# A hybrid SSD/conformer decoder step: column-grouped norm sums with a joining matmul, and a new order of units in the conformer projection

**Trace summary.** One profiled execution on the slowest core, in us unless ns is written; L12 is line 12 of the kernel. 1 busy time (PEld: TensorE's weight loads), 2 busy tenths in 40 slices (PEclk: granted clock), 3 DMA queues, 4 the chain that ended last, 5 costly groups with the idle time before them and its releaser, 6 DMA issues.

```text
span 2278.6 us, 32129 instructions
## 1 busy us (share of the span) xinstructions
PE 2050.6 (90%) x12559; PEld 1524.5 (67%) x12559; DVE 659.9 (29%) x1577; ACT 260.6 (11%) x604; POOL 274.5 (12%) x478
## 2 busy tenths in 40 slices
PE   7599999999999999999999999999977787777873
PEld 3177777767777777777777766777656565655651
DVE  3246466761300223323323323110221111111114
ACT  1100000010300100111112120000040000000002
POOL 1005051341000000011111100000001111111110
PEclk9799999999999999998868779999978999999996
DMA  9974545556365344263322426564477999999994
GB/s 377 379 238 159 181 161 173 169 203 203 112 219 185 119 139 147 74 192 114 98 86 86 132 96 222 184 190 148 171 314 292 414 406 409 399 400 389 407 380 170
DMA packets 242822, 509.14 MB, mean 223 GB/s; under 512 B 18327, under 2 KB 208979, under 8 KB 212467
## 3 DMA queue, kind: packets, MB, share of 16 engines
q1 hardware_dynamic: 232813, 496.06, 60.1%
q0 software_dynamic: 9904, 11.66, 1.5%
HBM read 500.01 MB, written 33.48 MB: 234 GB/s over the span
## 4 chain that ended last, share of the span: by engine, by line
PE 75%; DMA 19%; DVE 2%; ACT 1%; issue 1%; SPq 1%; POOL 0%; DVEq 0%; POOLq 0%; ACTq 0%
PE bank L1153 41%; DMA ring<-in_w_exp_up 10%; PE bank L1346 6%; PE bank L1161 5%; PE bank L1544 4%; DMA ring<-in_w_exp_gate 4%; DMA ring<-in_w_ada 4%; PE bank L1568 3%; PE bank L1172 2%; PE bank L1376 2%; PE bank L1190 1%; PE bank L1362 1%; PE bank L1338 1%; PE bank L1332 1%; PE bank L1529 1%
## 5 line engine op out<-in xcount | busy, mean ns | idle before, releaser
L1153 PE MATMUL bank<-hT,ring 128*128 128x288 f32 x2304 | 566.2, 409 | 3.1 <-DVE hT L1665 3.1
L1153 PEld LDWEIGHTS bank<-hT,ring 128*128 128x128 f32 x2304 | 439.4, 191 | 132.2 <-issue 11.0
L1153 PE MATMUL bank<-work,ring 128*128 128x288 f32 x1536 | 376.7, 407 | 5.9 <-DVEq L1931 5.0
L1153 PEld LDWEIGHTS bank<-work,ring 128*128 128x128 f32 x1536 | 291.0, 190 | 94.6 <-issue 7.7
L1544 PE MATMUL bank<-work 128*64 128x128 f32 x2048 | 132.3, 293 | 55.4 <-issue 36.2
L1544 PEld LDWEIGHTS bank<-work 128*64 128x64 f32 x2048 | 125.6, 149 | 71.6 <-issue 48.7
L1544 PE MATMUL bank<-ring,work 128*64 128x128 f32 x2048 | 127.7, 288 | 49.1 <-DMA ring<-in_w_exp_gate 34.9
L1544 PEld LDWEIGHTS bank<-ring,work 128*64 128x64 f32 x2048 | 121.1, 145 | 65.2 <-issue 48.1
L1346 PE MATMUL bank<-hT,ring 128*128 128x288 f32 x512 | 136.2, 427 | 0.0
L1726 DVE SCALAR_TENSOR_TENSOR rs<-work,vcol,rs 128x256 f32<-128x256 f32 x232 | 133.4, 575 | 0.0
L1726 DVE SCALAR_TENSOR_TENSOR stat<-work,vcol,stat 128x256 f32<-128x256 f32 x232 | 128.0, 552 | 0.0
(11 more groups left out here) (343 smaller groups left out, 1648.6 us busy)
## 6 DMA issues: line engine op xcount, KB each, us to landing
ring<-in_w_in SPq DMA_DIRECT2D x52, 2048.0 KB, 8.4
ring<-in_w_ada SPq DMA_DIRECT2D x48, 2048.0 KB, 12.6
ring<-in_w_exp_down SPq DMA_DIRECT2D x32, 2048.0 KB, 13.6
work<-in_w_exp_gate SPq DMA_DIRECT2D x16, 2048.0 KB, 17.5
work<-in_w_exp_up SPq DMA_DIRECT2D x16, 2048.0 KB, 22.9
ring<-in_w_exp_gate SPq DMA_DIRECT2D x16, 2048.0 KB, 18.3
ring<-in_w_exp_up SPq DMA_DIRECT2D x16, 2048.0 KB, 23.2
ring<-in_w_conf_out SPq DMA_DIRECT2D x8, 2048.0 KB, 10.5
```

What stands on the lines that cost most here:

```text
L1153: mm = nc.tensor.matmul(bank[b][:, 0:T], ring[:, s, kk, j * P:(j + 1) * P], rhs[:, kk], start=(kk == 0), stop=(kk == KC - 1))
```

**Old kernel.**

| what | value |
|---|---|
| time, median of 3 runs | 2274.07 us (2264.82 to 2275.19) |
| the profiled execution: its own time, its span | 2280.44 us, 2278.6 us |
| PE busy | 2050.6 us (90% of the span) |
| DVE, ACT, POOL busy | 659.9, 260.6, 274.5 us |
| chain that ended last: PE, DMA | 75%, 19% |
| ones matmuls on the chunks of `work` and `hT` (two passes each), busy | 32.0 us x128, 8.1 us x32 |
| dt projection, 96 passes, in the chain | 12.42 us |
| one modulation unit "a" on PE, 16 passes, in the chain | 1.83 us |
| issue to landing of 2 MB, median: `w_in`, `w_conf_out` | 8.4 us, 10.5 us |
| POOL multiplication of 128x1024 in the scan | 1.89 us |

**Computes.**

```python
h = _rmsnorm(x, norm_mix_g) * (1 + sc1) + sh1
z, xbc, dt_raw, glu_in, gate_ssd, gate_conf = _split(h @ w_in, IN_SPLITS)
...
dt = jax.nn.softplus(dt_raw + ssd_dt_bias)            # 32 heads
y, s_last = _ssd(xs, dt, a, bm, cm, ssm0)             # chunked scan, 4 groups
y = y + ssd_d * xs
y = y.reshape(bsz, t, G, K * P) * jax.nn.silu(z)
y = _rmsnorm(y, ssd_norm_g.reshape(G, K * P))         # per group of 512 channels
ssd_branch = y.reshape(bsz, t, SSD_INNER) @ w_ssd_out
u = u_a * jax.nn.sigmoid(u_g)
v, cconv_new = _causal_dwconv(u, cconv0, conf_conv_w, conf_conv_b)
v = jax.nn.silu(_layernorm(v, conf_ln_g, conf_ln_b))  # over 2048 channels
conf_branch = v @ w_conf_out
mixed = (sigmoid(gate_ssd) * ssd_branch + sigmoid(gate_conf) * conf_branch) @ w_o
x = x + g1 * mixed
# then: RMSNorm, modulation, router, 32 experts, final RMSNorm
```

**Modification.**

- The LayerNorm's two sums: chunk c goes to column group c % 4 (32 columns of ones, output partitions 32g to 32g+31), VectorE copies the four partial sums out of PSUM, and one matmul with all ones joins them (the divisor becomes 32 D).
- The dt projection: the weights are the stationary operand, 32 heads in each of the four column groups, over all 288 tokens; ScalarE copies the result out, and three small matmuls with a selector (`headsum`) add the groups and turn the tokens to the partitions. The join of the sum of squares stands between the two.
- The group norm: group q is summed in column group q. GpSimd squares the first three groups after the scan's last gate projection, ScalarE only the last. Mean, root and reciprocal are done once for all groups in one tile; four matmuls of one row spread them to 128 partitions before unit 3, and VectorE multiplies from PSUM.
- The conformer projection's twelve units go from `pappappappap` to `aaaapppppppp`.

```diff
@@ -51,12 +51,12 @@
-MIXED = "pappappappap"
+CO_UNITS = "aaaapppppppp"
 SO_UNITS = "aaaappappappapap"
 WOVEN = "ppca" * 8
-PHASES = [("ada", 1, "a" * 16), ("glu", 1, WOVEN), ("z1", 1, "papapapa"), ("co", 1, MIXED), ("xbc", 3, "pppp"), ("z2", 1, "pppp"), ("gs", 2, "pppp"), ("so", 1, SO_UNITS),
+PHASES = [("ada", 1, "a" * 16), ("glu", 1, WOVEN), ("z1", 1, "papapapa"), ("co", 1, CO_UNITS), ("xbc", 3, "pppp"), ("z2", 1, "pppp"), ("gs", 2, "pppp"), ("so", 1, SO_UNITS),
           ("wo", 1, "pppppppp"), ("rt", 1, "aaaaaaaa")]
 AROWS, ACOLS = 2, 2048
 SEG = KC // AROWS
...
@@ -293,7 +293,9 @@
         squares = [hflat[:, 512:512 + D], hflat[:, 512 + D:512 + 2 * D], hflat[:, 0:512]]
         sp_abs, sp_e, sp_u, sp_ln, sp_d, sp_z, sp_m = [carve(TMP + KC * T + KC * H + 96 * n, 3, H) for n in range(7)]
-        grs = carve(TMP + 4096, G, T)
+        grs = carve(TMP + 4096, T)
+        dtp = carve(TMP + 5792, T)
+        headsum = carve(TMP + 6400, H)
         bank = [ctx.enter_context(nc.psum_tensor(f"bank{b}", [P, 512], F32)) for b in range(8)]
...
@@ -732,6 +734,12 @@
                     gp.tensor_tensor(s0[:, par], s0[:, par], bc(dec, P), ALU.mult).then_inc(S["scaled"], 1)
+            gp.wait_ge(bank_ready[4], use("ssd", 4, KC - 1))
+            for q in range(G - 1):
+                gp.wait_ge(S["y_done"], 4 * (q + 1))
+                z_ = zb[:, 4 * q:4 * q + 4]
+                gp.tensor_tensor(hT[:, 4 * q:4 * q + 4], z_, z_, ALU.mult).then_inc(S["gsq_pool"], 1)
+
             gp.wait_ge(S["merged"], KC)
             gp.wait_ge(bank_ready[3], use("wo", 3, 3))
             for par in range(2):
@@ -896,6 +904,12 @@
                     square(vb, sq_ln, ("centred", 1))
             walk("z1", None, z1_unit)
+            ac.wait_ge(S["conv_ready"], 1)
+            ac.wait_ge(bank_ready[6], use("dt", 6))
+            act.mark(ac.activation(dtp, bank[6][:, 0:T], ACT.Copy))
+            act.wait(ac)
+            ac.sem_inc(bank_free[6], 1)
+            ac.sem_inc(S["dt_rows"], 1)
             root(2)
             for c in range(KC):
                 if c % 4 == 0:
@@ -986,11 +1000,9 @@
                                   ACT.Copy).then_inc(bank_free[4], 1)
             ac.wait_ge(S["y_done"], KC)
-            for q in range(4):
-                ac.activation(hT[:, 4 * q:4 * q + 4], zb[:, 4 * q:4 * q + 4], ACT.Square).then_inc(S["gsq_ready"], 1)
-            for q in range(4):
-                ac.wait_ge(S["gmean_ready"], q + 1)
-                ac.activation(grs[:, q], grs[:, q], ACT.Sqrt).then_inc(S["groot_ready"], 1)
+            ac.activation(hT[:, KC - 4:], zb[:, KC - 4:], ACT.Square).then_inc(S["gsq_ready"], 1)
+            ac.wait_ge(S["gmean_ready"], 1)
+            ac.activation(grs, grs, ACT.Sqrt).then_inc(S["groot_ready"], 1)
             ac.wait_ge(S["part_zero"], 2)
             def gate_sigmoid(u):
@@ -1190,6 +1202,22 @@
                     mm = nc.tensor.matmul(bank[b][:, 0:T], ones[:], src[:, c], start=(n == 0), stop=(n == len(chunks) - 1))
                 mm.then_inc(bank_ready[b], 1)
+            def part_sum(name, src, b, squares=None):
+
+                fill(name, b)
+                for c in range(KC):
+                    if squares is not None and c % 4 == 0:
+                        pe.wait_ge(S["squares_ready"], squares + c // 4 + 1)
+                    g = c % 4
+                    mm = nc.tensor.matmul(bank[b][32 * g:32 * g + 32, 0:T], ones[:, 0:32], src[:, c], start=(c < 4),
+                                          stop=(c >= KC - 4))
+                mm.then_inc(bank_ready[b], 1)
+
+            def join_sum(name, b):
+
+                fill(name, b, 1)
+                nc.tensor.matmul(bank[b][:, 0:T], ones[:], stat[:], start=True, stop=True).then_inc(bank_ready[b], 1)
+
             pe.wait_ge(S["consts_ready"], 1)
             pe.wait_ge(S["c_loaded"], 32)
             fill("c", 4)
@@ -1249,17 +1277,24 @@
                 if u == 6:
                     pe.wait_ge(S["conv_ready"], 1)
                     pe.wait_ge(S["vsamp_ready"], 1)
-                    ones_sum("ln", vb, 6, range(KC))
+                    part_sum("ln", vb, 6)
+                    join_sum("ln", 6)
             project("z1", hT, before=conv_sums)
-            ones_sum("lnsq", sq_ln, 5, range(KC), squares=4)
+            part_sum("lnsq", sq_ln, 5, squares=4)
             pe.wait_ge(S["wdt_loaded"], 16)
             fill("dt", 6)
+            for k in range(KC):
+                g = k % 4
+                mm = nc.tensor.matmul(bank[6][H * g:H * (g + 1), 0:T], wdt[:, k], hT[:, k], start=(k < 4), stop=(k >= KC - 4))
+            mm.then_inc(bank_ready[6], 1)
+            join_sum("lnsq", 5)
+            pe.wait_ge(S["dt_rows"], 1)
+            pe.wait_ge(S["headsum_ready"], 1)
+            fill("dt", 6, 1)
             for q, (t0, rows) in enumerate(TOK):
-                for k in range(KC):
-                    mm = nc.tensor.matmul(bank[6][0:rows, H * q:H * (q + 1)], hT[:, k, t0:t0 + rows], wdt[:, k],
-                                          start=(k == 0), stop=(k == KC - 1))
+                mm = nc.tensor.matmul(bank[6][0:rows, H * q:H * (q + 1)], dtp[:, t0:t0 + rows], headsum, start=True, stop=True)
             mm.then_inc(bank_ready[6], 1)
             project("co", vb, rhs_ready=[("vb_free", lambda q: 4 * q)])
@@ -1380,9 +1415,23 @@
             def group_sums(u):
                 if u == 1:
+                    fill("gn", 5)
+                    for k in range(4):
+                        for q in range(G - 1):
+                            pe.wait_ge(S["gsq_pool"], q + 1)
+                            nc.tensor.matmul(bank[5][32 * q:32 * q + 32, 0:T], ones[:, 0:32], hT[:, 4 * q + k],
+                                             start=(k == 0), stop=(k == 3))
+                    pe.wait_ge(S["gsq_ready"], 1)
+                    for k in range(4):
+                        mm = nc.tensor.matmul(bank[5][32 * (G - 1):, 0:T], ones[:, 0:32], hT[:, 4 * (G - 1) + k],
+                                              start=(k == 0), stop=(k == 3))
+                    mm.then_inc(bank_ready[5], 1)
+                if u == 3:
+                    pe.wait_ge(S["grs_ready"], 1)
                     for q in range(G):
-                        pe.wait_ge(S["gsq_ready"], q + 1)
-                        ones_sum("gn", hT, q, range(4 * q, 4 * q + 4))
+                        fill("gn", q)
+                        nc.tensor.matmul(bank[q][:, 0:T], ones[32 * q:32 * q + 1, :], grs[32 * q:32 * q + 1], start=True,
+                                         stop=True).then_inc(bank_ready[q], 1)
             project("so", zb, before=group_sums, rhs_ready=[("y_ready", lambda q: q)])
             pe.wait_ge(S["merged"], KC)
@@ -1639,9 +1688,14 @@
             take("vec", 6)
             ve.tensor_copy(vcol[:, 512:896], bank[6][:, 0:384]).then_inc(bank_free[6], 1)
-            def inv_rms(name, b, n, width):
+            def part_row(name, b):
                 take(name, b)
+                ve.tensor_copy(stat[:], bank[b][:, 0:T]).then_inc(bank_free[b], 1)
+
+            def inv_rms(name, b, n, width, k=0):
+
+                take(name, b, k)
                 ve.tensor_scalar(stat[:], bank[b][:, 0:T], 1.0 / width, EPS, ALU.mult, ALU.add).then_inc(S["mean_ready"], 1)
                 ve.wait_ge(S["root_ready"], n)
                 ve.sem_inc(bank_free[b], 1)
@@ -1729,8 +1783,9 @@
             dve.wait(ve)
             ve.sem_inc(S["conv_ready"], 1)
-            take("ln", 6)
-            dve.link(ve, ve.tensor_scalar(stat[:], bank[6][:, 0:T], 1.0 / D, None, ALU.mult))
+            part_row("ln", 6)
+            take("ln", 6, 1)
+            dve.link(ve, ve.tensor_scalar(stat[:], bank[6][:, 0:T], 1.0 / (32 * D), None, ALU.mult))
             ve.sem_inc(bank_free[6], 1)
             ve.wait_ge(S["vsamp_ready"], 1)
             for q in range(4):
@@ -1738,13 +1793,15 @@
                 dve.mark(ve.tensor_tensor(v_, v_, stat[:].unsqueeze(1).broadcast_to([P, 4, T]), ALU.subtract))
                 dve.wait(ve)
                 ve.sem_inc(S["centred"], 1)
-            inv_rms("lnsq", 5, 2, D)
+            ve.tensor_reduce(headsum, ident[:].rearrange("p (a j) -> p j a", a=4), AX_X, ALU.add).then_inc(S["headsum_ready"], 1)
+            part_row("lnsq", 5)
+            inv_rms("lnsq", 5, 2, 32 * D, k=1)
             for q in range(4):
                 v_ = vb[:, 4 * q:4 * q + 4]
                 ve.tensor_tensor(v_, v_, rs[:].unsqueeze(1).broadcast_to([P, 4, T]), ALU.mult).then_inc(S["v_ready"], 1)
-            take("dt", 6)
+            take("dt", 6, 1)
             ve.wait_ge(S["small_loaded"], 80)
             dve.mark(ve.tensor_tensor(dt_tok[:, 0:2], bank[6][:, 0:2 * H].rearrange("p (q h) -> p q h", q=2),
                                       rows_bc[:, 0:1].broadcast_to([P, 2, H]), ALU.add))
@@ -1915,19 +1972,19 @@
             dve.link(ve, ve.memset(part_mix, 0.0))
             ve.sem_inc(S["part_zero"], 1)
+            take("gn", 5)
```

(23 more changed lines are left out.)

**Outcome.** Slower: a run takes 0.72% more time than it did.

| | kernel before | changed kernel |
|---|---|---|
| median of 34 runs each | 2275.11 us (2240.29 to 2293.60) | 2277.89 us (2259.58 to 2287.38) |
| the profiled execution: its own time, its span | 2280.44 us, 2278.6 us | 2270.87 us, 2269.1 us |
| PE busy | 2050.6 us | 2029.8 us |

A gain of 8 us was forecast; the changed kernel's median is 2.8 us (0.12%) longer instead, and 1.9 us above the forecast range. The ratio is 1.0072, 95% interval 1.0047 to 1.0097, but the ratios in this document set against each other only runs within 1.5% of a kernel's quickest, which here keeps 15 of the kernel before's 34 widely spread runs and all 34 of the changed kernel's, so medians of all runs stand beside them. The means of all runs differ by 4.8 us (95% interval -0.3 to 10.0). So the forecast gain is excluded; that the kernel got slower is likely and not certain.

What follows compares the result with a forecast made beforehand. The prediction took TensorE to bound the kernel through its chain of waits; 1 to 2 us gained at the conformer projection and 6.5 us at the scan's end made about -8 us, so 2266 us, range 2256 to 2276.

Steps and rivals of the forecast that it cites:

- The sums in column groups: LayerNorm sums and dt product: four passes share the time of one, so each falls to about 2 us.
- Little of it survives at co, the conformer projection: Conformer projection: "p" weights wait behind the state load, first "p" block 7 us after the old start; net 1 to 2 us gained.
- the end of co: End of the conformer projection: the modulation's 2.65 us with its turn leave it, about 3 us.
- The group norm: Scan's end: sums fall from 8.08 us to about 4, one reciprocal replaces the first of four; 6.5 us gained.
- Sum: about -8 us, passed on to the end: Whole kernel: the gains at the conformer projection and the scan's end reach the end time, about 8 us less.
- The other side that was named: Conformer projection: first queued load lands only with the last, some 14 us later, longer cold restart; about 2281 us; slower 0.09.

**Why the prediction was wrong.**

**The main cause.** The change shortens TensorE's chain by about 8 us, as forecast, but the changed kernel runs at a lower mean granted clock: 0.923 over its executions, against 0.932 to 0.934 in four sets of runs of the kernel before. Its median is 2277.89 us against 2275.11. The time is lost in the scan, in code that the change doesn't touch: a chunk of the scan takes 17.6 us at the full clock and 20.8 to 23.9 us when TensorE falls to 1.2 GHz during its small matmuls. What shows it are runs in which the gate projection's dense matmuls were dealt out over the chunk in both kernels. In the kernel before the scan's clock rose from 0.81 to 0.96 and 0.97, and the standard deviation of its runs fell from 14 us to 2; the two kernels' mean clocks came to 0.952 and 0.951. The kernel before then took 2232.93 us and the changed one 2227.28: a gain of 5.7 us (4.6 in the means), and the stretches that the change touches are 4.8 us shorter in their traces.

**The sums in column groups: right.** The forecast was about 2 us each for the sums and for dt; they take 1.94 to 1.99 us, from 7.96 and 12.42. The Trainium skill, TensorEngine Tiling (Array Packing), section Theoretical Speedup, gives up to four times where the small dimension, here the 32 columns of the stationary operand, is 32 or less. The trace agrees for the sums, 7.96 to 1.99 us, a factor of 4.0.

**Little of it survives at co, the conformer projection: right, with the net sign off.** The forecast was that the weights of co's first unit "p" must wait for the state load, which waits for dtA, so that 1 to 2 us are gained. PE waited 20.2 us for that block, and from the first sum to xbc's first matmul the stretch became 1.3 us longer. Two terms were off. The first p began 54.4 us behind the first sum, after 45.7 in the kernel before: 8.7 us later and not 7, as its weights were used 10.2 us after the state load's issue and not 8.5 (the page before has 10.5 us from issue to landing for `w_conf_out`). And the end of co gave back 1.2 us (4.10 to 2.88), not 3: the small matmuls on dtA and half of the transposes, which used to run while ScalarE worked on the modulation, now run by themselves. With the state load moved behind co's loads the wait fell to 4.3 us and the stretch by 16 us, which shows the cause of the wait.

**The group norm: right, and undersized.** Forecast 6.5 us, measured 9.0 from the last gate projection to the steady run. The forecast counted one reciprocal of four; in the kernel before TensorE also waited 1.31, 1.84 and 1.85 us for VectorE ahead of the three later groups, and in the changed kernel the 128 passes of unit 3 run as one row. The group norm's part alone brought the median from 2264.53 to 2260.95 us, less than the runs' spread can settle. That the two terms still add up to about -8 is partly luck: co came out some 3 us worse than forecast and the group norm 2.5 better.

**The step that failed: "Sum: about -8 us, passed on to the end".** It took every stage outside the edit to keep its time. With co's old order put back the chain was 20 us shorter than before and the median 1 us; with the state load last, 24 us and 6; with the LayerNorm and dt part and the new order alone, the same chain length as before and 18 us more (2282.23 against 2264.53). All kernels with the new LayerNorm and dt parts and the scan as it was ran at mean clocks of 0.921 to 0.927. At an equal mean clock each differed from the kernel before by about what its chain says, to a few us (the changed one -12, co's order back -22, the state load last -24).

**The other side that was named was not the one that came.** The prediction's way to end slower was that co's first weights land only with the last of the four queued loads, 14 us late, and about 2281 us. The block came 3 us later than forecast (619.0 us and not 616), and half of that lay ahead of the edit, as the first sum began 1.5 us later in that trace. That the time ended only 3 us from 2281 is chance.

**What stays open.** How the new LayerNorm and dt parts lower the clock of a scan 400 us later isn't settled. It is not the pause ahead of co by itself: filled with dense matmuls it left 2277.22 us. It is not the stall at the loop's jump back: brought from 4.62 to 2.63 us it left 2283.30 us. A pause put into the kernel before gave two groups of times, 10 and more us to either side of the kernel before's median, and decides nothing. That the lower clock lies in the scan rests on the runs with the gate projection dealt out. Single traces don't show it: with the scan as it was, it took 318.9 to 333.3 us in the three traces without the new LayerNorm and dt parts and 320.8 to 333.1 in the six with them, at 0.80 to 0.83 in both; no trace shows the scan's mean over many runs.

**What to carry to other kernels.**

Work taken off the busiest engine is worth what the next wait in line leaves: look for what a load queued in program order waits for before reordering the units that need it. A stage whose matmuls are small can decide a kernel's time by its clock though PE reads 99% busy; deal the dense matmuls out between the small ones there before tuning elsewhere, since until then differences of 10 us drown in it. Judge a change of half a per cent by many runs with their clocks beside them, not by a pair of traces.

**What was not expected of the hardware.**

- Dealing out 16 dense matmuls over a chunk of small ones, with no change of work, took the scan's granted clock from 0.81 to 0.96 and the kernel from 2276.00 to 2232.93 us. The Trainium skill, TensorE: Matmul & The Clock Gate, section What's actually happening, says that activity releases the throttle. The traces agree in this: the scan stood at 0.81 with its small products in one long stretch, and at 0.96 with dense matmuls between them. PE's busy share doesn't show the difference, 99% in both (324.90 of 327.57 us, and 161.16 of 164.00 with 136.07 of 137.00).
- The stall where a loop jumps back depends on where the loop lies in the engine's program: one added wait ahead of it took it from 2.67 to 4.32 us, 26 tiny matmuls and a wait that restored the place to within two instructions took the changed kernel's from 4.62 to 2.63.
